# Compressed softmax inside the attention loop, its input from PSUM, the own stream rows turned back, slots taken at the last score

## The diff under test

The kvc projection is copied from PSUM straight into the layout that the compression reads (`Xc`), in four copies for each tile; the buffer `kvcT` and eight SBUF-to-SBUF transfers go. The own rows of the normed stream are turned back from `hown` by eight products into a PSUM bank and copied to `hres`; the load of x, the load of its norm rows and the first layer norm go. The gated product `yT` is formed earlier among the compressed scores' operations. The last part of the compressed softmax moves into the loop (at s = 2), its transposes to s = 4. The compressed values are added for two head groups at a time, in the two column halves. Slots 140, 144 and 148 get a use of their own from the last key tile on, 112 is taken later, 116 is no slot until cross-attention is done, and 152, 172 and 180 are taken after the last score instead of after the fourth tile of the output product.

```diff
+ALL_SCORED = HALF_SCORED + 0.25
 PLACES = [
...
     (STATES_BUILT, used("xo", 7), O_SLOTS[:1]),
+    (used("k", 3), used("gmn", 7), (140,)),
+    (used("k", 3), used("w1", 3), (144, 148)),
...
     (used("w1", 0), EVERY, (28,)),
-    (used("w1", 0), used("xq", 7), (112,)),
-    (used("w1", 0), used("gmn", 7), (116,)),
+    (used("w1", 7), used("xq", 7), (112,)),
...
     (HALF_SCORED, EVERY, (168, 176)),
-    (used("nsa", 4), EVERY, (136, 152, 172, 180)),
+    (ALL_SCORED, EVERY, (152, 172, 180)),
+    (used("nsa", 4), EVERY, (136,)),
...
-    kvcT = at("kvcT", [P, 4, T], 112)
     kS = at("kS", [P, 4, 2, T], 168, F32R)
-    Xc = [at(f"Xc{o}", [P, 2, NKV, 8, 32], at_) for o, at_ in enumerate((136, 80))]
+    Xc = [at(f"Xc{o}", [P, 2, NKV, 8, 32], at_) for o, at_ in enumerate((112, 80))]
...
+                elif SLOTS[r] in (152, 172, 180) and FREED_BY[c] == used("sso", 3):
+                    sp_.wait_ge(score_done, UNITS)
...
             for t in range(4):
                 split(t + 6)
                 act.wait_ge(w_used, used("kvc", t))
-                copy(kvcT[:, t, :].rearrange("p (b q n) -> p b q n", b=4, q=4),
-                     bank[t % 2][:, :].rearrange("p (b n q) -> p b q n", b=4, q=4)).then_inc(kvc_ready, 1)
+                for e in range(2):
+                    for odd in range(2):
+                        last = copy(Xc[0][64 * odd:64 * odd + 64, t // 2, 2 * (t % 2) + e, :, :].rearrange("p (b q) n -> p b q n", b=2),
+                                    bank[t % 2][64 * e:64 * e + 64, 256 * odd:256 * odd + 256].rearrange(
+                                        "p (b n q) -> p b q n", b=2, q=4))
+                last.then_inc(kvc_ready, 1)
...
-            act.wait_ge(kvc_ready, 4)
-            act.wait_ge(wst_ready, 8)
-            for zz in range(2):
-                for e in range(2):
-                    src = kvcT[64 * e:64 * e + 64, 2 * zz:2 * zz + 2, :]
-                    dst = Xc[0][:, zz, e:NKV:2, :, :].rearrange("p h i n -> p h (i n)")
-                    for odd in range(2):
-                        act.dma_start(dst[64 * odd:64 * odd + 64], src[:, :, 256 * odd:256 * odd + 256]).then_inc(xc_landed, 16)
             split(14)
             split(15)
-            act.wait_ge(xc_landed, 8 * 16)
...
             act.wait_ge(mix_gates_ready, 1)
             act.activation(gate_ssm[:, :], gate_ssm[:, :], ACT.Sigmoid).then_inc(mix_gates_ready, 1)
+            act.wait_ge(h0_turned, 9)
+            copy(hres[:, :], bank[4][:, :]).then_inc(hres_ready, 2)
             act.wait_ge(w_used, used("gn", 0))
             act.activation(gates[:, :, :], bank[7][:, 0:3 * NPAIR].rearrange("p (m b) -> p m b", b=3), ACT.Sigmoid).then_inc(
...
 
-            act.dma_start(hres[:, :], I["xp"]).then_inc(rows_landed[0], 16)
-            act.wait_ge(y_done, 2)
-            act.dma_start(norm_rows[:, :, :], I["lnrows"]).then_inc(rows_landed[0], 16)
...
-                if s == UNITS:
-                    deviation(0)
             act.wait_ge(turned, UNITS)
-            act.dma_start(late_rows[:, :], I["late_rows"]).then_inc(rows_landed[1], 16)
-            act.dma_start(row_sel[:, :], I["row_sel"]).then_inc(rows_landed[1], 16)
+            act.dma_start(late_rows[:, :], I["late_rows"]).then_inc(rows_landed, 16)
...
             dve.wait_ge(s_done, 4)
+            dve.wait_ge(kvc_ready, 4)
             positions(0)
             positions(1)
-
-            dve.wait_ge(wst_ready, 8)
-            dve.memset(hidK[:, :, :, NCMP:32], 0.0)
-            dve.memset(hidV[:, :, :, :, NCMP:32], 0.0).then_inc(cmp_ready, 1)
...
-            dve.wait_ge(xc_landed, 8 * 16)
             dve.wait_ge(w_used, used("w1", 7))
+            dve.memset(hidK[:, :, :, NCMP:32], 0.0)
+            dve.memset(hidV[:, :, :, :, NCMP:32], 0.0).then_inc(cmp_ready, 1)
             link(dve.memset(Vbd[:, :, :, :], 0.0))
...
             link(dve.tensor_reduce(cmax[:, :], Tc[:, :, :], AX.X, ALU.max))
+            dve.wait_ge(y_turned, 2)
+            tt(yT[:, :, :].rearrange("p (e j) t -> p j e t", e=2), gT[:, :, :].rearrange("p (e j) t -> p j e t", e=2),
+               bank[6][:, 0:4 * OWN].rearrange("p (j e t) -> p j e t", j=2, e=2), ALU.mult).then_inc(yT_ready, 1)
             link(dve.tensor_scalar(cmax[:, :], cmax[:, :], MAX_FLOOR, None, ALU.max))
             link(tt(Tc[:, :, :], Tc[:, :, :], over_blocks(cmax[:, :]), ALU.subtract))
             tt(Tc[:, :, :], Tc[:, :, :], over_blocks(ctab[:, CT["slope"]]), ALU.mult).then_inc(tc_ready, 1)
-            dve.wait_ge(y_turned, 2)
-            tt(yT[:, :, :].rearrange("p (e j) t -> p j e t", e=2), gT[:, :, :].rearrange("p (e j) t -> p j e t", e=2),
-               bank[6][:, 0:4 * OWN].rearrange("p (j e t) -> p j e t", j=2, e=2), ALU.mult).then_inc(yT_ready, 1)
-            dve.wait_ge(pc_ready, 1)
-            link(dve.tensor_reduce(wcmp[:, :], Tc[:, :, :], AX.X, ALU.add))
-            link(dve.tensor_scalar(wcmp[:, :], wcmp[:, :], 1e-30, None, ALU.max))
-            link(dve.reciprocal(wcmp[:, :], wcmp[:, :]))
-            dve.wait_ge(gates_ready, 1)
-            link(tt(wcmp[:, :], wcmp[:, :], gates[:, :, 0], ALU.mult))
-            tt(Tc[:, :, :], Tc[:, :, :], over_blocks(wcmp[:, :]), ALU.mult).then_inc(tc_ready, 1)
+            def compressed_weights():
+
+                dve.wait_ge(pc_ready, 1)
+                link(dve.tensor_reduce(wcmp[:, :], Tc[:, :, :], AX.X, ALU.add))
+                link(dve.tensor_scalar(wcmp[:, :], wcmp[:, :], 1e-30, None, ALU.max))
+                link(dve.reciprocal(wcmp[:, :], wcmp[:, :]))
+                dve.wait_ge(gates_ready, 1)
+                link(tt(wcmp[:, :], wcmp[:, :], gates[:, :, 0], ALU.mult))
+                tt(Tc[:, :, :], Tc[:, :, :], over_blocks(wcmp[:, :]), ALU.mult).then_inc(tc_ready, 1)
+
...
-            def moments_of(x):
-
-                link(dve.bn_stats(lst[:, :], x))
-                dve.bn_aggr(lmv[:, :], lst[:, :]).then_inc(ln_local, 1)
-
...
             for s in range(UNITS + 1):
                 if s < UNITS:
                     row_max(s)
-                if s == 2:
+                if s == 4:
                     dve.wait_ge(cturned, 1)
                     dve.tensor_copy(PTc[:, :, :], bank[7][:, 0:2 * P].rearrange("p (k n) -> p k n", k=2)).then_inc(
                         ptc_ready, 1)
                 if s >= 1:
                     normalizer(s - 1)
+                if s == 2:
+                    compressed_weights()
                 if s == 6:
                     dve.wait_ge(w_used, used("sso", 3))
                     dve.wait_ge(mix_gates_ready, 2)
                     tt(mixed[:, :], bank[4][:, :], gate_ssm[:, :], ALU.mult).then_inc(ssm_mixed, 1)
                 elif s == 13:
                     branch_sum(0)
-                elif s == 15:
-                    dve.wait_ge(rows_landed[0], 32)
-                    moments_of(hres[:, :])
-
-            layer_norm(0, hres[:, :])
+
             branch_sum(1)
 
             dve.wait_ge(mix_gates_ready, 3)
...
                               w2[:, 1, kk, 0:HD], kk == 0, kk == 1)
             last.then_inc(w_used, 1)
 
+            for k in (0, 4, 1, 5, 2, 6, 3, 7):
+                e, c = k // 4, P * (k % 4)
+                last = mm(bank[4][64 * e:64 * e + 64, c:c + P], own(k), ident, True, True)
+            last.then_inc(h0_turned, 1)
+
             w = landed(PLACE["gn", 0])
             pe.wait_ge(y_ready, 2)
             for k in range(KT):
...
             pe.wait_ge(mix_gates_ready, 3)
             score(2)
             pe.wait_ge(yT_ready, 1)
+            pe.wait_ge(hres_ready, 2)
             packed("sso", lambda k: yT[:, k, :], 4, 4)
 
-            pe.wait_ge(tc_ready, 2)
-            for k in range(2):
-                last = pe.transpose(bank[7][:, P * k:P * k + P],
-                                    Tc[:, 4 * k:4 * k + 4, :].rearrange("p m n -> p (m n)"), ident)
-            last.then_inc(cturned, 1)
+            def turn_blocks():
+
+                pe.wait_ge(tc_ready, 2)
+                for k in range(2):
+                    last = pe.transpose(bank[7][:, P * k:P * k + P],
+                                        Tc[:, 4 * k:4 * k + 4, :].rearrange("p m n -> p (m n)"), ident)
+                last.then_inc(cturned, 1)
 
...
                     pe.wait_ge(ssm_mixed, 1)
                 c = P * (m % 4)
                 o = [bank[PV_BANKS[m // 4]][64 * br:64 * br + 64, c:c + P] for br in range(2)]
+                if m == 1:
+                    pe.wait_ge(ptc_ready, 1)
+                if m % 2:
+                    mm(bank[PV_BANKS[m // 4]][0:64, c - P:c], Vbd[:, m // 2, m % 4 - 1, :], PTc[:, m // 4, :], False, True)
+                    mm(o[1], Vbd[:, m // 2, m % 4, :], PTc[:, m // 4, :], True, False)
                 for kt in range(4):
                     for br in range(2):
                         v = 256 * br + HD * (m // 2)
```

(63 more changed lines are left out.)

## The program it belongs to

```
h = layer_norm(x, ln_emb_g, ln_emb_b)
z = h @ w_in                                   # u, q, kv_c, kv_s, kv_w, gates
y_ssm = s5_branch(u, ...)                      # state space, gelu, glu, @ ssm_w_out
# native sparse attention, per query block:
k_c, v_c = mlp(blocks of 32 rows of kv_c + cmp_pos)          # 31 compressed blocks
s = q . k_c * scale - slope * dist
p_cmp = masked_softmax(s, dist >= 0);   o_cmp = p_cmp . v_c
o_slc, o_win = the same with the full keys of the two other branches
o = gate0 * o_cmp + gate1 * o_slc + gate2 * o_win
y_nsa = o @ nsa_w_out
mixed = (gate_ssm * y_ssm + gate_nsa * y_nsa) @ w_out
h = layer_norm(alpha * h + mixed)
h = layer_norm(alpha * h + cross_attention(h, mem))
h = layer_norm(alpha * h + (silu(h @ w_gate) * (h @ w_up)) @ ffn_w_out)
```

## Baseline

| what | value |
|---|---|
| device time, median of 3 runs | 349.61 us |
| the profiled execution: its own time, its span | 350.14 us, 348.3 us |
| span of the 8 cores | 342.6 to 348.3 us |
| TensorE busy in the slowest core | 332.2 us (95%) |
| VectorE, ScalarE, GpSimd busy | 172.8, 121.6, 25.6 us |
| moved by DMA | 96.53 MB, mean 277 GB/s |
| DMA share of busy time, 30 to 110 us | 0.47 (30 to 60), 0.63 (60 to 90), 0.55 (90 to 110) |
| DMA share, 110 to 320 us | 0.95 to 1.06 |
| GB/s from 160 to 320 us, in stretches | 305 to 352 |
| attention loop | from about 174 to 201 us |
| first landing wait for w_fout, last product of it | 331.5 us, 341.6 us |

### Its profile

How to read it: one execution, slowest core, us unless ns; L and a number is a source line. 1 busy time by engine, 2 the same in 40 slices (tenths; PEclk the granted TensorE clock), 3 DMA queues, 4 the chain that set the end, 5 groups by cost and what they waited for, 6 DMA issues and landing times.

```text
span 348.3 us, 5689 instructions; the slowest of 8 cores (342.6 to 348.3 us)
## 1 busy us (share of the span) xinstructions
PE 332.2 (95%) x2309; PEld 217.8 (63%) x2309; DVE 172.8 (50%) x418; ACT 121.6 (35%) x231; POOL 25.6 (7%) x28
## 2 busy tenths in 40 slices
PE   6699999999999999999999999999999999999973
PEld 3477887665587785998568865745546533345631
DVE  3686699589782999573476733322410400000004
ACT  3657912543144113464378822304122020110200
POOL 3640000000000000000045400000000000000000
PEclk9989999999999999999999999999999999999998
DMA  7995085556874999999999999999999999999960
GB/s 204 309 325 194 9 294 183 181 182 215 235 215 125 283 274 313 322 337 342 342 310 317 342 352 319 330 340 327 339 332 310 323 338 320 329 326 327 344 246 32
DMA packets 28776, 96.53 MB, mean 277 GB/s; under 512 B 3254, under 2 KB 4918, under 8 KB 28622
## 3 DMA queue, kind: packets, MB, share of 16 engines
q1 hardware_dynamic: 26912, 92.93, 82.4%
q10 hardware_dynamic: 1838, 3.24, 3.2%
HBM read 93.93 MB, written 0.26 MB: 270 GB/s over the span
## 4 chain that ended last, share of the span: by engine, by line
PE 74%; DMA 14%; DVE 5%; ACT 3%; ACTq 2%; SPq 1%; issue 1%; POOL 0%
PE bank L1140 67%; DMA slot<-w_fout 5%; DMA Xc<-kvcT 5%; PE bank L1168 4%; DMA slot<-w_u 4%; ACTq L500 2%; PE bank L1302 1%; PE bank L1189 1%; DVE bnst L700 1%; DVE wlo L694 1%; ACT VA L392 1%; PE bank L1291 1%; DVE Tc L694 0%; ACT hF L417 0%; DVE Sr L998 0%
## 5 line engine op out<-in xcount | busy, mean ns | idle before, releaser
L1140 PE MATMUL bank<-slot,aT 128*64 128x256 f32 (+2 forms) x416 | 68.6, 481 | 0.0
L1140 PEld LDWEIGHTS bank<-slot,aT 128*64 128x64 f32 x416 | 28.6, 137 | 33.2 <-issue 26.2
L400 ACT ACTIVATE whi<-slot 128x1024 fp32r<-128x1024 f32 x16 | 16.9, 1056 | 45.4 <-PE bank L1140 41.9
L1140 PE MATMUL bank<-whi,hHi 128*128 128x512 f32 x64 | 22.1, 409 | 4.1 <-ACT whi L400 2.8
L1140 PE MATMUL bank<-hHi,whi 128*128 128x512 f32 x64 | 25.7, 401 | 0.0
L1140 PE MATMUL bank<-hLo,whi 128*128 128x512 f32 x64 | 25.0, 391 | 0.0
L1140 PE MATMUL bank<-hHi,wlo 128*128 128x512 f32 x64 | 24.9, 390 | 0.0
L694 DVE TENSOR_TENSOR wlo<-slot,whi 128x1024 fp32r<-128x1024 f32 x13 | 16.9, 1304 | 14.9 <-ACT whi L400 14.7
L1140 PE MATMUL bank<-slot,hown 128*64 128x512 f32 (+1 forms) x128 | 23.9, 506 | 0.0
L1140 PE MATMUL bank<-slot,sT 128*64 128x256 f32 x176 | 20.9, 383 | 2.7 <-DMA slot<-w_fout 2.7
L681 POOL TENSOR_SCALAR Sr<-Sr,winv,gates 128x512 f32<-128x512 f32 x16 | 12.3, 768 | 152.0 <-DVE winv L1005 151.8
(11 more groups left out here) (260 smaller groups left out, 550.5 us busy)
## 6 DMA issues: line engine op xcount, KB each, us to landing
slot<-w_fin SPq DMA_DIRECT2D x32, 512.0 KB, 18.7
slot<-w_fout SPq DMA_DIRECT2D x22, 512.0 KB, 19.1
slot<-w_finb SPq DMA_DIRECT2D x16, 384.0 KB, 16.6
slot<-w_gms SPq DMA_DIRECT2D x8, 512.0 KB, 13.8
slot<-w_q SPq DMA_DIRECT2D x8, 512.0 KB, 5.5
slot<-w_gmn SPq DMA_DIRECT2D x8, 512.0 KB, 10.6
slot<-w_w SPq DMA_DIRECT2D x8, 512.0 KB, 10.5
slot<-w_nsa SPq DMA_DIRECT2D x8, 512.0 KB, 18.5
```

The source lines that it names most:

```text
L400: act.activation(whi[WHI_OF[c]][:, :], slot[SLOT_OF[tile]][:, :], ACT.Copy).then_inc(w_hi_ready, 1)
L1140: return pe.matmul(o, w, a, start=start, stop=stop)
```

## Forecast, written ahead of the run

DMA engines and TensorE were taken to run neck and neck from 110 us on. Waits for last weight tiles 2.7, yT 0.7 and compressed weights 1.5 sum to 4.9 us: 349.6 becomes 344.7 us, range 341.6 to 348.6.

## Timing with the edit

The kernel needs nearly the same time, 0.38% less.

The changed kernel takes 348.27 us against 349.76 us (medians of 15 runs each): the ratio is 0.9962, 95% interval 0.9945 to 0.998. By the ratio that is 1.3 us faster, where 4.9 us had been forecast. (Slow runs, of 369 us and more, in which some cores showed a lower clock, are left out of the ratio.) The slowest core of the profiled execution is now core 3, with 346.5 us; the cores lie between 343.4 and 346.5 us.

What follows compares the result with a forecast made beforehand.

Steps and rivals of the forecast that it cites:

- The saved transfers: DMA from 110 us on: 1.8 MB fewer at 330 GB/s, 5.6 us, so the last weight tile lands that much earlier.
- TensorE's waits for w_fout: Last weight tiles on the slowest core: seven waits, 2.7 us, expected to vanish as tiles land earlier.
- The gated product: TensorE's wait for yT, 0.7 us, expected to go because yT is formed before the rest of the compressed scores.
- The compressed weights: Between the exponential and first row maximum at the attention loop's head; moved into the loop, they give back 1.5 us.
- a danger, for the third row maximum: Attention loop: compressed weights inside it delay that maximum and cost TensorE its gains; with the narrow copies, 351 us.
- The paired compressed values and the eight turning products: TensorE: pairing saves some tenths of a us, turning the stream rows costs about as much; counted as zero.
- The layer norm that goes: The dropped layer norm: taken to have been off the path, with no term in the sum.
- The other danger named: First 110 us: four narrow copies per tile delay ScalarE's weight splits; with the delayed third row maximum, 351 us.

## Review

### Why the prediction was wrong

The main cause: the change saved some 5 us of transfers, and the transfer engines lost nearly all of it again before the end, most of it by standing still. Weights are loaded ahead into slots. Between 255 and 265 us the engines stood still for 0.2 us before and for 4.0 us after (mean of the cores). The next slots come free only with the second pass over the value tiles of cross-attention, and TensorE reached it at 261.2 us before and at 261.0 us after (core 3), whatever had landed by then. A smaller gap between 200 and 210 us and a lower rate just behind the hole (304 instead of 323 GB/s from 265 to 285 us) took the rest: counted in bytes, the three stretches make up 1.8 MB, all that had been saved. So from 285 us on the transfers are about where they were before, and the last stretch of TensorE, from the last turn of the stream to the end, took 68.2 us instead of 68.1 us (means of eight cores).

Five runs, each compared by its ratio to the kernel before beside it, show that the hole is the cause. With the slots released one pass earlier (the second pass multiplying other tiles) the changed kernel took 344.5 us where the kernel before took 348.1 us, which is 2.7 us less than without the release; no core waited for w_fout, and that last stretch took 65.1 us in every core. The kernel before, which had no hole, gained 0.8 us by the same release. With 1.57 MB of useless loads put into the changed kernel it kept its ratio to the kernel before (0.9966 against 0.9962; 0.9977 when two thirds of them came later). With the slots released early, the same loads cost 1.9 us (346.4 instead of 344.5 us).

Point by point:

- The saved transfers (5.6 us) were to let the last tile land that much earlier, so that the 2.7 us of TensorE's waits for w_fout vanish. This is the step that failed. The size of the saving was right: SyncE was 5.3 us further ahead when it ran out of slots. What was missed is that a saving in a full stretch holds only up to the next place where the transfers run out of slots. The waits were 1.8 us before and 1.7 us after, averaged over the cores. The row of nines before the change hid that place: a backlog of issued transfers just bridged the 12.5 us in which SyncE had nothing to issue (17.6 us after). Nor are the waits the whole price of tiles that land late, as the products between them run slower too: in core 3 the release took 3.9 us out of the last stretch, where the waits had been 2.4 us.
- The gated product was to come 0.7 us earlier. It did, by 0.8 us: 3.6 instead of 4.4 us after the compressed scores.
- The compressed weights, moved into the loop, were to give back 1.5 us at its head. This step failed too. The first row maximum came 1.7 us earlier, counted from the first operation on the compressed scores, but VectorE has the same operations to do before the pipeline is full, and now in a place where the fourth row maximum and the copy of the turned weights, for which TensorE's third turn waits, stand behind them. From the gated product to the first value product it took 8.1 instead of 7.2 us, a loss of 0.9 us that used up the 0.8 us of the point above. With the weights left out it was 7.2 us. The prediction had named this as a danger, for the third row maximum.
- The paired compressed values and the eight turning products were to cancel. They about do: 0.9 us more for the turn, 0.8 us less in the loop, and 0.3 us less behind it, where the products of the dropped norm had stood.
- The layer norm that goes was taken to be off the path: no run isolates it; the trace before shows no wait of TensorE for it.
- The other danger named, narrow copies on ScalarE that delay the weight splits, did not show: TensorE came to the turn of the tile m7T, at the end of that part, at 110.6 to 113.4 us before and at 110.5 to 112.1 us after, and from there to the first product of the compression (its input is `Xc`) it took no longer than before.

Of the 4.9 us forecast, then, the 2.7 us did not come, and the 0.7 and 1.5 us came to 0.3 us in all of TensorE's work from the first Xc product to the last stream turn. Where the rest of the measured 1.3 us comes from is not isolated by a run. In the two profiled executions the first Xc product came at 142.4 us before and at 141.9 us after (means), and in the latest core at 143.9 and 142.7 us: what is left seems to be won ahead of it, by the slowest cores above all. As one execution of each is compared there, this is a hint and no more. The Trainium skill ("DMA: Bandwidth & Descriptors", section "Specifications") puts the limit from HBM at about 358 GB/s for each core. In this case the stretches from 140 to 200 us and from 210 to 250 us ran at 325 to 333 GB/s in both kernels wherever the engines' share was 0.99 or 1.00, below that figure (single stretches of 5 us read higher, 372 GB/s in one shown above).

### What to carry to other kernels

When transfers and compute run neck and neck, look in the issues of the loading engine for the longest stretch without a free slot, and ask whether the transfers are ahead or behind there: time saved earlier can be lost at it, and from there on the end moves with the engine that frees the slots. A tile that is passed over twice holds its slot for both passes; released in the first one it was worth 2.7 us on top of the saved transfers, and 0.8 us without them. (A form of this that multiplies the right tiles was not tried.) And an operation moved off the front of a pipeline is free only if the engine that does it has slack before the pipeline is full.

### What the runs showed that had not been expected

- A DMA share of 1.0 over 200 us did not mean that its bytes set the end: 1.57 MB more (4.8 us at 330 GB/s) left the ratio at 0.997.
- Added to the idle stretches, such loads slowed no other stage of TensorE: from the first Xc product to the last stream turn it was 135.0 us in core 3 with the changed kernel and with the bytes put back.
- Behind a pause the engines' share was back at 1.00 at once, but not their rate: from 265 to 285 us it was 304 GB/s in the changed kernel and 304 to 318 GB/s in all four kernels with a hole, against 323 GB/s in the kernel before and 323 to 332 GB/s in all four without one (means of the cores). The cause is open; a share of 1.0 does not give the rate.
